# One 512-column matmul for two 256-column ones in the first expert product, tiles 57 to 127 of each expert layer

## The chip, the cores and the metric

The kernel runs on one core of a Trainium2 chip. The time is the device time of one launch, in microseconds (us), as a median of several executions; everything below is in us unless it says ns.

## What is computed

Two blocks of a small language model run over 256 tokens of width 1024, all in float32. The first block has two layers; each ends in a feed-forward stage with 16384 single-neuron experts (`peer_ffn`):

```python
# per block of 128 tokens; xb is tokens x 1024
q = (xb @ w_q).reshape(PEER_TOKEN_BLOCK, PEER_HEADS, 2, PEER_HALF)
s = jnp.einsum('thcd,hckd->thck', q, sub_keys).astype(jnp.float32)
# ... the 16 best of 128 x 128 experts for each of 8 heads: eidx, gate
h = jax.nn.gelu(jnp.einsum('thkd,td->thk', u[eidx], xb), approximate=False)
# ... then y = sum over heads and choices of gate * h * v[eidx]
```

The kernel does not gather experts. It computes gelu(u x) for all 16384 experts and all 256 tokens as a dense product, multiplies by a gate matrix that is zero where an expert was not chosen, and multiplies by v, densely again.

## The kernel before

**Precision.** A float32 product is made of three products of rounded operands (fp32r). Each operand is split into a high part (rounded) and a low part (the rest), and high x high, high x low and low x high are summed in PSUM. For a weight tile of 128 x 1024, ScalarE makes the high part (`round_tile`, the ACT row of line 3045) and VectorE the low part (`lower_tile`, line 1572); for the first 22 tiles of a layer GpSimd makes it. The inputs `hT[:, q, k, :]` are split once for the layer: q = 0 is high, q = 1 low; k counts eight slices of 128 of the width 1024.

**The first product.** Tile i (0 to 127) holds 128 experts of u. `hidden(i)` on TensorE waits for the split tile and for the bank (the Gelu of tile i - 4), and then does 8 x 3 matmuls of 256 columns (line 1069) into columns 0 to 255 of one of four PSUM banks. ScalarE's `hidden(i)` takes the Gelu of it into `hid[:, i % 3]` (line 3061), SyncE writes that to HBM (line 686) six tiles later in its queue, and it is read back (line 695) in the second product.

**The second product.** Tile n = 128 + v holds 128 rows of peer_v. VectorE multiplies the gates by the hidden values (`apply_gates`, line 2588), ScalarE and VectorE split the result (`weigh`, lines 3067 and 2592), and TensorE's `output(v, tb)` does 2 x 6 matmuls of 512 columns (line 1113) into banks 0 to 3. Banks 2 and 3 are also two of the banks of the first product, so the second half of `output(0, ...)` waits until the Gelu of tile 127 is done.

**The gates.** From tile 57 on the gate matrix is made beside the first product, in 32 groups: VectorE builds the one-hot operands (`onehots(g)`: lines 2575, 2576 and twice 2581), TensorE multiplies them behind tile 59 + 2g (`gates(g)`, line 1090, 12 matmuls), and ScalarE puts the result in place (line 3054). GpSimd adds the gate values by indirect DMA and then loads them back in 8 parts of 1 MB (line 830): the first two when its own work is done, which falls at about the 30th group, each later one when VectorE's `apply_gates` reaches a multiple of 16, the first of these at `apply_gates(0)`.

**What sets the order.** Each engine runs a list written by hand, in order, and the engines wait for one another on semaphores. The loops around the change, with i as the tile:

- ScalarE, step i: `round_tile(i + 3)`, which needs its load and the end of TensorE's tile i, since three split buffers exist; then `hidden(i)`; then the placing of a group, if TensorE made one behind tile i; from i = 125 on also `weigh(i - 125)`.
- VectorE, step i: `lower_tile(i + 3)`; at i = 57 the routes (`take_routes`, some small instructions); then `onehots(g)` for the group that is due behind tile i + 2, so at i = 57, 59, ... 119; from i = 124 on `weigh` and `apply_gates`.
- SyncE: `load(n)` waits until tile n - 3 is lowered; with the load of tile n it also issues the store of the hidden tile n - 6, and in the second product the reading back ahead of the load. A store waits for the Gelu of its tile.

Two such layers (peer0 and peer1) run one after the other in the program, with other mixers between.

## Time and profile before

| what | us |
|---|---|
| runs of the kernel | 2515.2, 2519.93, 2521.05; median 2519.93 |
| the profiled execution: device time | 2508.8 |
| its span, first to last instruction | 2506.7 |
| mean granted TensorE clock | 0.985 of full |
| TensorE busy in the span | 2408.6 (96%) |
| VectorE / ScalarE / GpSimd busy | 1720.6 / 1182.1 / 636.2 |
| first product of layer 0, tiles 57 to 127 | 458.5 to 687.8 |
| first product of layer 1, tiles 57 to 127 | 1397.7 to 1626.9 |

The timeline view gives one line for each instruction or merged run of equal ones: its start, how long it lasted, engine, source line, operation, output and input, and in brackets how long the engine had been idle before it and which work ended that. An instruction's row can overlap the next one on the same engine, so what one costs in a row of many is the distance from start to start. In the window view a clock of 1.00 is 2.4 GHz on TensorE and 0.50 is 1.2 GHz.

### The profile page before, as it was taken

What the parts mean: (1) busy time and instruction counts of PE and PEld (TensorE: products, weight loads), DVE (VectorE), ACT (ScalarE), POOL (GpSimd) and SP (SyncE); (2) the same over time, 40 slices, a digit from 0 to 9 for tenths busy, and PEclk for the clock granted to TensorE, in tenths of its full rate; (3) what the DMA queues carried; (4) which work ended last, traced back from release to release, by engine and by line L of the source; (5) the groups of instructions that cost most, each with busy time, mean ns of one, the idle gap of its engine ahead of it and who ended that gap; (6) DMA issues with size and microseconds to landing.
All of it is one profiled execution on the core that took longest, in us unless ns stands there. A gap on an engine that the chain in (4) does not pass through costs nothing.

```text
span 2506.7 us, 40353 instructions
## 1 busy us (share of the span) xinstructions
PE 2408.6 (96%) x15761; PEld 2183.1 (87%) x15761; DVE 1720.6 (69%) x2988; ACT 1182.1 (47%) x1745; POOL 636.2 (25%) x378
## 2 busy tenths in 40 slices
PE   7998999999999999978999999999999899999999
PEld 7867999999987788767999999988888788787997
DVE  6566699666666766756699666666666667655675
ACT  4444454544454455434454544454555554445433
POOL 0000387786400000010387777400000102000000
PEclk9999999999999999989999999999999999999999
DMA  7754589888988777572589888988877542244655
GB/s 261 234 166 152 183 229 226 220 203 202 261 267 272 263 258 242 167 266 80 183 230 229 215 207 203 260 268 271 276 259 241 183 128 91 83 128 127 185 164 173
DMA packets 245196, 517.26 MB, mean 206 GB/s; under 512 B 61712, under 2 KB 131344, under 8 KB 242448
## 3 DMA queue, kind: packets, MB, share of 16 engines
q1 hardware_dynamic: 197920, 473.46, 61.2%
q0 software_dynamic: 43776, 33.70, 6.9%
q10 hardware_dynamic: 3312, 7.53, 0.9%
q8 instruction: 125, 2.05, 0.3%
q14 instruction: 63, 0.52, 0.1%
HBM read 463.08 MB, written 51.51 MB: 205 GB/s over the span
## 4 chain that ended last, share of the span: by engine, by line
PE 84%; DVE 9%; ACT 3%; DMA 3%; issue 1%; ACTq 0%; SPq 0%; DVEq 0%
PE psum L1069 28%; PE psum L1113 26%; PE psum L867 21%; DVE rounded L1572 3%; PE psum L1090 2%; PE psum L1231 1%; DMA sb<-in_peer_v 1%; ACT rounded L2662 1%; DMA sb<-in_ret_w_in 1%; PE psum L1050 1%; PE psum L999 1%; DVE sb L1607 0%; ACT rounded L3045 0%; DVE sb L1628 0%; PE psum L1197 0%
## 5 line engine op out<-in xcount | busy, mean ns | idle before, releaser
L1572 DVE TENSOR_TENSOR rounded<-sb,rounded 128x1024 fp32r<-128x1024 f32 (+3 forms) x748 | 877.3, 1175 | 600.2 <-ACT rounded L3045 372.2
L3045 ACT ACTIVATE rounded<-sb 128x1024 fp32r<-128x1024 f32 x512 | 543.1, 1061 | 737.1 <-PE psum L1069 351.2
L1069 PE MATMUL psum<-rounded 128*128 128x256 f32 x6144 | 752.8, 284 | 0.0
L1069 PEld LDWEIGHTS psum<-rounded 128*128 128x128 f32 x6144 | 740.6, 192 | 0.0
L1113 PE MATMUL psum<-rounded,weights 128*128 128x512 f32 x3072 | 700.6, 390 | 5.7 <-DVE weights L2592 5.3
L1113 PEld LDWEIGHTS psum<-rounded,weights 128*128 128x128 f32 x3072 | 576.8, 188 | 128.9 <-DVE rounded L1572 5.0
L867 PE MATMUL psum<-rounded 128*128 128x256 f32 (+1 forms) x3924 | 592.0, 312 | 33.2 <-DVE rounded L1572 21.0
L867 PEld LDWEIGHTS psum<-rounded 128*128 128x128 f32 x3924 | 541.1, 194 | 80.6 <-DVE rounded L1572 22.4
L822 POOL DMA_INDIRECT gates<-sb x256 | 470.8, 1839 | 139.8 <-issue 91.7
L2662 ACT ACTIVATE rounded<-sb 128x1024 fp32r<-128x1024 f32 (+4 forms) x280 | 265.8, 955 | 404.1 <-PE psum L867 266.1
L813 POOL TENSOR_TENSOR rounded<-sb,rounded 128x1024 fp32r<-128x1024 f32 x44 | 109.1, 2486 | 250.9 <-ACT rounded L3045 250.4
L830 POOL DMA_DIRECT2D sb<-gates x16 | 8.7, 545 | 486.4 <-DVE sb L2588 478.0
L2588 DVE TENSOR_TENSOR sb<-sb 128x256 f32<-128x256 f32 x256 | 107.2, 419 | 0.8 <-DMA sb<-hidden 0.7
L2592 DVE TENSOR_TENSOR weights<-sb,weights 128x256 fp32r<-128x256 f32 x256 | 107.1, 418 | 0.0
L3067 ACT ACTIVATE weights<-sb 128x256 fp32r<-128x256 f32 x256 | 102.7, 401 | 8.3 <-DVE sb L2588 8.1
L3061 ACT ACTIVATE sb<-psum 128x256 f32<-128x256 f32 x256 | 93.2, 364 | 0.1
L2581 DVE TENSOR_TENSOR halves<-halves,small 128x768 bf16<-128x768 bf16 x128 | 65.8, 555 | 2.2
L806 POOL DMA_DIRECT2D gates<-sb x32 | 17.2, 540 | 195.0 <-PE psum L867 194.7
L867 PE MATMUL psum<-rounded,hid_parts 128*128 128x512 f32 x264 | 60.1, 389 | 0.0
L867 PEld LDWEIGHTS psum<-rounded,hid_parts 128*128 128x128 f32 x264 | 49.4, 188 | 10.3 <-DVE rounded L1572 0.2
L1090 PE MATMUL psum<-halves 128*128 128x128 bf16 x768 | 55.5, 220 | 1.3 <-DVE halves L2581 1.3
L867 PE MATMUL psum<-rounded,memory_hi_lo 128*128 128x512 f32 x192 | 48.0, 406 | 3.8 <-DVE rounded L1572 3.4
(396 smaller groups left out, 1469.5 us busy)
## 6 DMA issues: line engine op xcount, KB each, us to landing
sb<-in_u_turned SPq DMA_DIRECT2D x256, 512.0 KB
sb<-in_peer_v SPq DMA_DIRECT2D x256, 512.0 KB
hidden<-sb SPq DMA_DIRECT2D x256, 128.0 KB
sb<-hidden SPq DMA_DIRECT2D x256, 128.0 KB, 4.4
sb<-in_ret_w_in SPq DMA_DIRECT2D x48, 512.0 KB
sb<-in_ffn_w_up SPq DMA_DIRECT2D x40, 512.0 KB
gates<-sb POOLq DMA_DIRECT2D x32, 512.0 KB, 6.5
sb<-in_peer_w_q SPq DMA_DIRECT2D x32, 512.0 KB
```

The lines of the kernel that those rows point to most:

```text
L813: gp.tensor_tensor(ring_lo[:, n % SPLIT, :], ring[:, n % RING, :], ring_hi[:, n % SPLIT, :].bitcast(F32), ALU.subtract).then_inc(pool_spli ...
L822: gp.indirect_dma_start(gates_kept[l], bass.IndirectOffsetOnAxis(place[:, hd, k:k + 1], 0), a["ijg"][:, 2, 0, hd, k:k + 1], None, compute_ ...
L867: mm = pe.matmul(o, a[p], b[q], start=(first and i == 0), stop=(last and i == 2), skip_group_check=True)
L1069: mm = pe.matmul(ps(bank, 1)[:, 0:T], u[p][:, k * P:(k + 1) * P], hT[:, q, k, :], start=(k == 0 and w == 0), stop=(k == KD - 1 and w == 2))
L1090: mm = pe.matmul(ps(4 + buf, 1)[:, q * P:(q + 1) * P], ij_onehot[:, buf, 1, q, :], gate_onehot[:, buf, p, q // 2, :, q % 2], start=(q == 0 ...
L1113: mm = pe.matmul(ps(2 * tb + c, 1), tile_w[:, buf, p, tb * P:(tb + 1) * P], v[q][:, c * BANK:(c + 1) * BANK], start=(i == 0 and w == 0), s ...
L1572: vec.tensor_tensor(ring_lo[0:k, part, 0:wide], ring[0:k, slot, 0:wide], ring_hi[0:k, part, 0:wide].bitcast(F32), ALU.subtract).then_inc(c ...
L2588: vec.tensor_tensor(G[:, :, i, :], G[:, :, i, :], by_half(hid_back[:, i % 4, :]), ALU.mult).then_inc(*own.mark(multiplied))
L2592: vec.tensor_tensor(by_half(tile_w[:, i % 3, 1, :]), G[:, :, i, :], by_half(tile_w[:, i % 3, 0, :]).bitcast(F32), ALU.subtract).then_inc(* ...
L2662: act.activation(ring_hi[0:k, n % SPLIT, 0:wide], ring[0:k, n % RING, 0:wide], ACT.Copy).then_inc(tile_hi, 1)
L3045: act.activation(ring_hi[:, n % SPLIT, :], ring[:, n % RING, :], ACT.Copy).then_inc(tile_hi, 1)
L3067: act.activation(by_half(tile_w[:, i % 3, 0, :]), G[:, :, i, :], ACT.Copy).then_inc(weights_hi, 1)
```

## The change

For tiles 57 to 127 of both layers TensorE multiplies the high weights by the high and the low inputs in one matmul of 512 columns, which fills the whole bank: columns 0 to 255 hold high x high, 256 to 511 high x low. The low weights times the high inputs are added to the first half as before. Then there are two halves to be added. ScalarE copies the second half to `hid` (this stands where the Gelu stood), VectorE adds the first half to it (`add_halves(i)`, right behind `lower_tile(i + 3)` in its step i), and ScalarE takes the Gelu of `hid` in place at the head of its step i + 1, ahead of `round_tile`.

```diff
+WIDE_FROM = 57
...
 # TensorE, hidden(i)
                     for k in range(KD):
+                        if i >= WIDE_FROM:
+                            pe.matmul(ps(bank, 1).rearrange("p (q t) -> p q t", q=2), u[0][:, k * P:(k + 1) * P], hT[:, :, k, :],
+                                      start=(k == 0), stop=(k == KD - 1), skip_group_check=True)
+                            mm = pe.matmul(ps(bank, 1)[:, 0:T], u[1][:, k * P:(k + 1) * P], hT[:, 0, k, :], start=False,
+                                           stop=(k == KD - 1), skip_group_check=True)
+                            continue
                         for w, (p, q) in enumerate(((0, 0), (0, 1), (1, 0))):
...
 # VectorE, vec_peer
+                wide_before = peers_before[phase] * (NK - WIDE_FROM)
+
+                def add_halves(i):
+                    vec.wait_ge(half_kept, wide_before + i - WIDE_FROM + 1)
+                    vec.tensor_tensor(hid[:, i % 3, :], ps(HIDDEN_BANKS[i % 4], 1)[:, 0:T], hid[:, i % 3, :], ALU.add).then_inc(
+                        *own.mark(halves_added))
...
                 for i in range(TURN_AFTER - 2, 2 * NK):
                     if i + 3 < 2 * NK:
                         lower_tile(first_u + i + 3)
+                    if WIDE_FROM <= i < NK:
+                        add_halves(i)
...
 # ScalarE, act_peer
                     act.wait_ge(chunks_done, first_u + i + 1)
-                    act.activation(hid[:, i % 3, :], ps(HIDDEN_BANKS[i % 4], 1)[:, 0:T], ACT.Gelu).then_inc(gelu_done, 1)
+                    if i >= WIDE_FROM:
+                        act.activation(hid[:, i % 3, :], ps(HIDDEN_BANKS[i % 4], 1)[:, T:], ACT.Copy).then_inc(half_kept, 1)
+                    else:
+                        act.activation(hid[:, i % 3, :], ps(HIDDEN_BANKS[i % 4], 1)[:, 0:T], ACT.Gelu).then_inc(gelu_done, 1)
+
+                def gelu(i):
+                    act.wait_ge(halves_added, wide_before + i - WIDE_FROM + 1)
+                    act.activation(hid[:, i % 3, :], hid[:, i % 3, :], ACT.Gelu).then_inc(gelu_done, 1)
...
                 for i in range(2 * NK):
+                    if WIDE_FROM < i <= NK:
+                        gelu(i - 1)
                     if i + 3 < 2 * NK:
                         round_tile(first_u + i + 3)
```

How the change puts the instructions in order is shown at two places. The first is VectorE between two groups of one-hots, in the middle of the stretch. Before (line 1572 is `lower`, 2575 to 2581 are `onehots`):

```order
L1572 TENSOR_TENSOR rounded<-sb,rounded 128x1024 x2
L2575 TENSOR_TENSOR halves<-doubled,small 128x512
L2576 TENSOR_TENSOR halves<-small 128x512
L2581 TENSOR_TENSOR halves<-halves,small 128x3x256 x2
L1572 TENSOR_TENSOR rounded<-sb,rounded 128x1024 x2
```

With the change (line 1580 is `lower`, 2459 the new addition, 2590 to 2596 `onehots`):

```order
L1580 TENSOR_TENSOR rounded<-sb,rounded 128x1024
L2459 TENSOR_TENSOR sb<-psum,sb 128x256
L1580 TENSOR_TENSOR rounded<-sb,rounded 128x1024
L2459 TENSOR_TENSOR sb<-psum,sb 128x256
L2590 TENSOR_TENSOR halves<-doubled,small 128x512
L2591 TENSOR_TENSOR halves<-small 128x512
L2596 TENSOR_TENSOR halves<-halves,small 128x3x256 x2
```

An addition now stands behind each lowering and ahead of the one-hots. The second place is ScalarE at the end of the first product (tiles 126, 127 and the first two of the second product). Before (3045 is `round_tile`, 3061 the Gelu, 3067 `weigh`):

```order
L3045 ACTIVATE rounded<-sb 128x1024
L3061 ACTIVATE sb<-psum 128x256
L3067 ACTIVATE weights<-sb 128x256
L3045 ACTIVATE rounded<-sb 128x1024
L3061 ACTIVATE sb<-psum 128x256
L3067 ACTIVATE weights<-sb 128x256
L3045 ACTIVATE rounded<-sb 128x1024
L3067 ACTIVATE weights<-sb 128x256
L3045 ACTIVATE rounded<-sb 128x1024
```

With the change (3064 is `round_tile`, 3081 the copy of a half, 3087 the Gelu, 3093 `weigh`):

```order
L3087 ACTIVATE sb<-sb 128x256
L3064 ACTIVATE rounded<-sb 128x1024
L3081 ACTIVATE sb<-psum 128x256
L3093 ACTIVATE weights<-sb 128x256
L3087 ACTIVATE sb<-sb 128x256
L3064 ACTIVATE rounded<-sb 128x1024
L3081 ACTIVATE sb<-psum 128x256
L3093 ACTIVATE weights<-sb 128x256
L3087 ACTIVATE sb<-sb 128x256
L3064 ACTIVATE rounded<-sb 128x1024
L3093 ACTIVATE weights<-sb 128x256
```

The Gelu of a tile has moved behind the next tile's place in the list: the last one, of tile 127, now stands behind the rounding of tile 130 and the `weigh` of 2. There are no more table loads on ScalarE than before.

## Rows read from the trace of the kernel before

**Rows 1.** The page: the chain by line; the group of the second product's matmuls.

```profile
PE psum L1069 28%; PE psum L1113 26%; PE psum L867 21%; DVE rounded L1572 3%; PE psum L1090 2%; PE psum L1231 1%; DMA sb<-in_peer_v 1%; ACT rounded L2662 1%; DMA sb<-in_ret_w_in 1%; PE psum L1050 1%; PE psum L999 1%; DVE sb L1607 0%; ACT rounded L3045 0%; DVE sb L1628 0%; PE psum L1197 0%
...
L1113 PE MATMUL psum<-rounded,weights 128*128 128x512 f32 x3072 | 700.6, 390 | 5.7 <-DVE weights L2592 5.3
```

**Rows 2.** Timeline of TensorE in the stretch: start, length, line, what, count.

```profile
546.13 0.87 PE L1090 MATMUL psum<-halves 128*128 128x128 bf16 x12
546.80 5.99 PE L1069 MATMUL psum<-rounded 128*128 128x256 f32 x48
552.63 0.87 PE L1090 MATMUL psum<-halves 128*128 128x128 bf16 x12
```

**Rows 3.** Timeline of ScalarE at the same time.

```profile
546.38 1.06 ACT L3045 ACTIVATE rounded<-sb 128x1024 fp32r<-128x1024 f32 x1 [1.55 <-PE psum L1069]
```

**Rows 4.** Timeline of VectorE at the same time.

```profile
547.47 1.23 DVE L1572 TENSOR_TENSOR rounded<-sb,rounded 128x1024 fp32r<-128x1024 f32 x1 [1.65 <-ACT rounded L3045]
548.62 0.42 DVE L2575 TENSOR_TENSOR halves<-doubled,small 128x512 bf16<-128x512 bf16 x1
...
549.67 1.03 DVE L2581 TENSOR_TENSOR halves<-halves,small 128x768 bf16<-128x768 bf16 x2
```

**Rows 5.** Groups by form: a VectorE addition of 256 columns from PSUM.

```profile
L1982 DVE TENSOR_TENSOR sb<-psum,sb 128x256 f32<-128x256 f32 x2 | 0.8, 415 | 0.0
```

**Rows 6.** Timeline in the second product, ScalarE waiting for VectorE.

```profile
785.72 0.42 DVE L2588 TENSOR_TENSOR sb<-sb 128x256 f32<-128x256 f32 x1
...
786.05 1.22 DVE L1572 TENSOR_TENSOR rounded<-sb,rounded 128x1024 fp32r<-128x1024 f32 x1
786.17 0.42 ACT L3067 ACTIVATE weights<-sb 128x256 fp32r<-128x256 f32 x1 [0.37 <-DVE sb L2588]
786.49 1.04 ACT L3045 ACTIVATE rounded<-sb 128x1024 fp32r<-128x1024 f32 x1
```

**Rows 7.** Timeline at the first group of gates: VectorE, TensorE.

```profile
466.96 1.03 DVE L2581 TENSOR_TENSOR halves<-halves,small 128x768 bf16<-128x768 bf16 x2
...
467.90 2.35 DVE L1572 TENSOR_TENSOR rounded<-sb,rounded 128x1024 fp32r<-128x1024 f32 x2
468.05 0.87 PE L1090 MATMUL psum<-halves 128*128 128x128 bf16 x12 [0.64 <-DVE halves L2581]
```

**Rows 8.** Timeline of TensorE: last group, last tiles, first of the second product.

```profile
669.75 0.87 PE L1090 MATMUL psum<-halves 128*128 128x128 bf16 x12
...
687.78 1.55 PE L1113 MATMUL psum<-rounded,weights 128*128 128x512 f32 x6
689.51 4.82 PE L1113 MATMUL psum<-rounded,weights 128*128 128x512 f32 x20 [0.18 <-ACT sb L3061]
```

**Rows 9.** The chain of waits, in order of time: a load without a gate part.

```profile
457.79 3.96 DMA sb<-in_u_turned
```

**Rows 10.** Timeline: two loads (SP), the roundings (ACT) that waited, a gate part.

```profile
665.85 0.33 SPq L675 DMA_DIRECT2D sb<-in_u_turned  x1
...
673.90 1.06 ACT L3045 ACTIVATE rounded<-sb 128x1024 fp32r<-128x1024 f32 x1 [2.07 <-DMA sb<-in_u_turned]
...
682.35 0.53 POOL L830 DMA_DIRECT2D sb<-gates  x1 [17.99 <-DVE sb L2588]
...
684.63 2.07 SPq L675 DMA_DIRECT2D sb<-in_peer_v  x1
...
692.67 1.06 ACT L3045 ACTIVATE rounded<-sb 128x1024 fp32r<-128x1024 f32 x1 [3.00 <-DMA sb<-in_peer_v]
```

**Rows 11.** Timeline of SyncE: the load of tile 130 and what goes before it.

```profile
680.75 0.32 SPq L686 DMA_DIRECT2D hidden<-sb  x1
...
681.75 0.34 SPq L675 DMA_DIRECT2D sb<-in_peer_v  x1
```

**Rows 12.** TensorE after an idle gap; the window behind it (last: clock, DMA share, GB/s).

```profile
1137.32 2.91 PE L927 MATMUL psum<-sb 128*128 128x128 f32 x16 [3.42 <-DVE sb L2023]
...
1138.00:1141.00 3.00, 3.00 (x15) 2.82 (x14) 1.23 (x1) 0.73 (x1) 0.00 (x0) 0.53 0.00 0
```

More of the change, by code:

```diff
@@ L413, in build @@
         gelu_done, multiplied = sem("gelu_done"), sem("multiplied")
+        half_kept, halves_added = sem("half_kept"), sem("halves_added")
         hid_stored = [sem(f"hid_stored{n}") for n in range(3)]
@@ L3039, in act_peer @@
                 d0, base, G = experts_before[phase], gates_before[phase], a["G"]
+                wide_before = peers_before[phase] * (NK - WIDE_FROM)
                 def round_tile(n):
```

## The prediction

> **What bounds the kernel now.** I read the chain of waits by line first: nearly all of it is TensorE's, 28% of the span the first expert product and 26% the second [rows 1]. Then the timeline of the stretch that the change touches. TensorE's rows close up: 24 matmuls of 256 columns take 2.90 us (48 take 5.80), the 12 of a group 0.71, and a pair of tiles with its group comes every 552.63 - 546.13 = 6.50 us with no idle time [rows 2]. ScalarE is idle for 1.55 us before it rounds a tile and VectorE for 1.65 us before it lowers it [rows 3, 4]. So both seem to have room, and each matmul saved seems to count. What the reader has to look for is in which order that room is used: rounding, lowering, one-hots and the Gelu wait on each other.
>
> **What TensorE saves.** A matmul of 256 columns costs 0.121 us from start to start, one of 512 columns 700.6 / 3072 = 0.228 [rows 1, 2]. A tile goes from 24 x 0.121 = 2.90 to 8 x (0.228 + 0.121) = 2.79, 0.11 less. Columns and operands multiplied are the same; what goes is eight times the part of a matmul that isn't columns, 0.121 - 256 / 2.4 GHz = 14 ns. Over 142 tiles that is 16 us of TensorE's work, the whole upper bound of the gain at this rate. The Trainium skill ("TensorE: Matmul & The Clock Gate", the section on 56 against 53.3 ns) puts the fixed part of a matmul at about 2.5 ns; by that the saving would be 0.02 us a tile and 3 us in all. The rows here show 14 ns, and the sum goes by them.
>
> **What the change adds.** Per tile one copy (beside other work: ScalarE does it behind the rounding while VectorE lowers), one addition on VectorE and one Gelu ahead of the next rounding. The last two lie in a loop. Follow one pair of steps, i with one-hots and i + 1 without, from start to start:
>
> - lowering, then addition: 1.15 (547.47 to 548.62) [rows 4]
> - addition to the start of the Gelu that waits for it: 0.45, as 785.72 to 786.17 for a VectorE operation of the same size [rows 6]
> - Gelu to rounding: 0.32 (786.17 to 786.49) [rows 6]
> - rounding to lowering: 1.09 (546.38 to 547.47) [rows 3, 4]
> - lowering to the second addition: 1.15
> - addition to one-hots: 0.33 (785.72 to 786.05) [rows 6]
> - one-hots to the next lowering: 1.05 + 0.94 = 1.99 [rows 4, 7]
>
> The sum is 6.48 us per pair. In the step with one-hots the Gelu and the rounding (0.32 + 1.09) lie beside the one-hots; in the other step nothing covers them. TensorE would need 2 x 2.79 + 0.71 = 6.29. So **the loop of ScalarE and VectorE becomes the bound**, and the pair costs 6.48 against 6.50 now. The gain of 0.22 a pair turns into a wait of TensorE for the one-hots, about 0.2 us ahead of each group. It starts at once, since the first group already finds TensorE waiting 0.64 us for its one-hots [rows 7]; the three cheaper tiles ahead only lengthen that, and the addition of tile 57 delays it by 0.33. From the first group to the last there are 31 pairs: 31 x 0.02 = 0.6 to 0.8 gained, 0.33 lost, **0.5 us earlier** at the last group.
>
> The addition reads PSUM, which no 256-column row in the stretch does; the nearest takes 415 ns and the same without PSUM 420 [rows 5, 6], so it has its price. The Trainium skill ("VectorE: DVE Perf Modes", the section on the TRN2 errata) gives a VectorE operation out of PSUM 62 cycles of 0.96 GHz more than one out of SBUF. By it, as an estimate, each addition costs 65 ns more, which would be 6.61 a pair and some 4 us a layer; these rows show no such difference. What stays open is the sum of seven steps and two hand-overs, which I bound at 0.1 us a pair either way: 3 us a layer.
>
> **The end of the first product.** Here the loop is shorter, as there are no one-hots: 1.15 + 0.45 + 0.32 + 1.09 = 3.01 us a tile, where TensorE needs 2.79 (now 2.90). What counts is the Gelu of tile 127, because the second half of the first output waits for it: its banks are those of the last tiles. Now that Gelu is on time: the second half starts at 689.51, 19.76 us behind the last group, with 0.18 idle [rows 8]. With the change the Gelu stands in step 128, behind the rounding of tile 130, its lowering and the addition. From the end of the last one-hots it is 1.15 + 0.45 to the Gelu of tile 120, 7 x 3.01 to that of tile 127 and 0.42 for it: 23.1 us. That is **3.4 us later** than 19.76. TensorE's own work in between is 0.71 + 6 x 2.79 + 6 x 0.228 = 18.8, so it stands idle for at least 4.3 us.
>
> **Loads that come into the loop.** Two roundings now arrive late without harm: one waits 2.07 us for a load issued 8.05 us earlier (665.85 to 673.90), while the first gate parts move [rows 10]. TensorE has tiles in hand then. In the new loop a rounding has to be on time; I count **1 us** (0 to 2). The second is worse. The load of tile 130 goes out at 681.75, 0.6 us ahead of the gate part of 682.35, and is in time [rows 10, 11]; the next, issued 2.3 us behind it, takes 8.04 us (684.63 to 692.67) [rows 10]. SyncE issues the store of a hidden tile ahead of the load, by 681.75 - 680.75 = 1.0 us [rows 11], and the store waits for the Gelu. With t the start of lowering tile 127, the Gelu of tile 124 is done at t + 1.15 + 0.45 + 0.42 = t + 2.0 and the load goes out at t + 3.0; the gate part, released by the first `apply_gates` as now, at t + 2.2. So the load falls behind it. Rounding 130 would be due at t - 1.09 + 3 x 3.01 = t + 7.9. With 4 us to land, as without a gate part [rows 9], it is there in time; with 8 it comes at t + 11, 3.1 us late, and the Gelu of tile 127 hangs on it. I take **2 us**, nearer to the row with a gate part.
>
> **The clock.** TensorE is then idle for 4 to 7 us. After 3.42 us of idleness (before 1137.32) the granted clock was 0.53 from 1138 to 1141, the lower of its two levels, 1.2 GHz, nearly throughout [rows 12]. From 1137.32 that is 3.7 us at about half speed, 1.7 us lost, and some more until it is back: **2.1 us** (0 to 2.5).
>
> **Sum.** Per layer - 0.5 + 3.4 + 1 + 2 + 2.1 = 8.0 us, twice 16. On the profiled execution that is 2508.8 + 16 = 2525; the median of the runs shown stands 11 us above it, 2519.93, so **2536 us**. The second product itself isn't touched: it is TensorE's, idle 5.7 us in all [rows 1], and starts late as it is. The copy and the second Gelu are each 0.4 us where ScalarE is idle for 1.55 [rows 3], except at the head of a step, which is counted. The later stores delay SyncE's next load only at the end, counted too. The skipped Gelu of tile i - 4, for which a bank waits, has three tiles of time.
>
> **Rivals.**
>
> - *The loop is longer than its steps* (slower still). Two more waits per tile could each cost something. At 6.6 a pair the last group is 3.7 us later than I say, the tail 0.5. Per layer 12, together 2544. For it: such sums tend to miss small hand-overs. Additions slower out of PSUM than out of SBUF would do it too, by 0.06 us each. Against: the steps are from start to start, waits included, and [rows 5, 6] show no slower addition. Chance 0.22, of which 0.07 for the additions. That is what the section on the TRN2 errata in the Trainium skill ("VectorE: DVE Perf Modes") would make of it.
> - *Only the tail's plain delay* (no change). The load of tile 130 lands in time, the roundings are not late, the clock holds. Per layer 3.4 - 0.5 = 2.9, 2526 in all. Against it speak the loads of 8 us and the clock after the gap. Chance 0.18.
> - *The loop isn't the bound* (faster). If VectorE and ScalarE overlap more than these rows show and a pair takes under 6.29, TensorE keeps its 0.22 a pair: 6.7 us at the last group, with 0.3 lost at the start. The loop then arrives at the end with about 2 us in hand, and TensorE waits some 2 there, which leaves 5 to 6 us a layer: 2508. It decides at 0.19 us less in seven steps; lowering alone, twice, would have to lose 8%. Nothing in the rows is so loose. Chance 0.07.
> - *My forecast*, 0.53.
>
> A measurement of this kernel can tell about 0.3%, 7.5 us, from no change. Faster by more takes the third rival, 0.07. Within it lie most of the second and the low edge of mine: 0.2. Slower is the rest, 0.73. The range takes in 3 us a layer for the pair and the ends of loads and clock: below, 2.9 - 3 = 0 a layer, 2520; above, 8 + 3.6 + 1.1 + 1.3 = 14 a layer, 2548.
>
> **What would show it.** Group to group should be 6.48 us (between 6.4 and 6.6), with TensorE idle about 0.2 ahead of each group, released by VectorE's one-hots. ScalarE's Gelu should follow VectorE's addition directly, its rounding no longer wait for TensorE. At the start of the second product TensorE should stand idle for 4 to 7 us, released by the Gelu on ScalarE, with a clock of 0.5 behind it. If groups come every 6.29, the loop was wrong; if TensorE isn't idle ahead of the second product, the tail was.

## The result, and the profile after

| | before | with the change |
|---|---|---|
| median of 6 runs each, same measurement | 2512.23 us | 2531.61 us |
| lowest to highest | 2507.26 to 2521.05 | 2524.51 to 2533.69 |
| ratio, 95% interval | | 1.0070 (1.0047 to 1.0093) |
| span of the profiled execution | 2506.7 us | 2522.7 us |
| mean granted clock of TensorE in it | 0.985 | 0.984 |

The kernel became slower by 19 us; the two profiled executions, one of each kernel, are 16.0 apart. The forecast was 16 us more, or 2536 from a median of 2519.93; in this measurement the kernel before stands 7.7 us lower than that, at 2512.23, so the fair comparison is 16 against 19 us, or 1.0064 against 1.0070. One execution of either kernel lies up to 9 us from its own median, so the exact 16.0 is in part chance.

The page of the kernel with the change: its size, busy times, the chain by engine and by line, and two groups.

```profile
span 2522.7 us, 38365 instructions
...
PE 2405.8 (95%) x14625; PEld 2117.6 (84%) x14625; DVE 1762.6 (70%) x3130; ACT 1226.7 (49%) x1887; POOL 632.7 (25%) x378
...
PE 67%; DVE 21%; ACT 5%; DMA 3%; issue 2%; ACTq 0%; SPq 0%; DVEq 0%
PE psum L1121 26%; PE psum L869 22%; PE psum L1077 13%; DVE rounded L1580 9%; ACT rounded L3064 3%; DVE halves L2596 2%; DVE sb L2459 2%; DVE halves L2591 1%; PE psum L1239 1%; DMA sb<-in_peer_v 1%; DMA sb<-in_u_turned 1%; DVE halves L2590 1%; ACT rounded L2679 1%; DMA sb<-in_ret_w_in 1%; PE psum L1052 1%
...
L1121 PE MATMUL psum<-rounded,weights 128*128 128x512 f32 x3072 | 702.9, 391 | 19.2 <-ACT sb L3087 14.4
```

Read it beside [rows 1]. There the first product was 28% of the chain in one line, L1069. Now only its unchanged tiles (L1077, 13%) are TensorE's. From tile 57 on the chain runs through lowering (L1580), rounding (L3064), one-hots (L2590 to L2596) and addition (L2459). That is the loop of the forecast, in the chain's own words. The busy share of VectorE went from 69% to 70% only: the loop isn't seen in it. The group of the second product (L1121) tells what the end costs: its idle time rose from 5.7 to 19.2 us, 14.4 of it released by the Gelu (L3087), its busy time from 700.6 to 702.9. Together 15.8 of the 16.0 us.

Timeline of TensorE with the change, in the stretch of [rows 2] and at the end of the first product [rows 8], with the same place in layer 1.

```profile
544.92 0.86 PE L1098 MATMUL psum<-halves 128*128 128x128 bf16 x12
...
546.03 0.40 PE L1071 MATMUL psum<-rounded 128*128 128x512 f32 x1
546.27 0.28 PE L1073 MATMUL psum<-rounded 128*128 128x256 f32 x1
546.39 0.40 PE L1071 MATMUL psum<-rounded 128*128 128x512 f32 x1
...
551.43 0.87 PE L1098 MATMUL psum<-halves 128*128 128x128 bf16 x12
...
667.85 0.87 PE L1098 MATMUL psum<-halves 128*128 128x128 bf16 x12
...
695.73 94.64 PE L1121 MATMUL psum<-rounded,weights 128*128 128x512 f32 x408 [6.75 <-ACT sb L3087]
...
1640.40 4.99 PE L1121 MATMUL psum<-rounded,weights 128*128 128x512 f32 x11 [7.63 <-ACT sb L3087]
```

The pair shown takes 6.51. The mean of all 31 pairs, from 467.16 to 667.85, is 6.474. The second half starts 27.88 us behind the last group instead of 19.76. In a wide tile a step k has one matmul of 512 columns and one of 256. This one takes 0.24 + 0.12 us (546.03, 546.27, 546.39), so 0.36, where the forecast had 0.349; this will matter.

Timelines of VectorE, then of ScalarE, in the loop and, for ScalarE, at the end of the first product.

```profile
547.77 1.23 DVE L1580 TENSOR_TENSOR rounded<-sb,rounded 128x1024 fp32r<-128x1024 f32 x1 [1.43 <-ACT rounded L3064]
548.91 0.42 DVE L2459 TENSOR_TENSOR sb<-psum,sb 128x256 f32<-128x256 f32 x1
549.25 0.42 DVE L2590 TENSOR_TENSOR halves<-doubled,small 128x512 bf16<-128x512 bf16 x1
...
550.35 1.03 DVE L2596 TENSOR_TENSOR halves<-halves,small 128x768 bf16<-128x768 bf16 x2
551.29 1.22 DVE L1580 TENSOR_TENSOR rounded<-sb,rounded 128x1024 fp32r<-128x1024 f32 x1
```

```profile
549.36 0.42 ACT L3087 ACTIVATE sb<-sb 128x256 f32<-128x256 f32 x1 [0.87 <-DVE sb L2459]
549.69 1.05 ACT L3064 ACTIVATE rounded<-sb 128x1024 fp32r<-128x1024 f32 x1
...
692.49 1.06 ACT L3064 ACTIVATE rounded<-sb 128x1024 fp32r<-128x1024 f32 x1 [2.12 <-DMA sb<-in_peer_v]
...
695.17 0.42 ACT L3087 ACTIVATE sb<-sb 128x256 f32<-128x256 f32 x1 [1.05 <-DVE sb L2459]
```

Waits by engine and line with the change, from the first group to the last of layer 0: us in total, times, longest.

```profile
ACT sb L3087 <- DVE sb L2459: 85.9, 62, 3.7
DVE rounded L1580 <- ACT rounded L3064: 44.5, 31, 1.5
...
PEld psum L1098 <- DVE halves L2596: 7.2, 31, 0.3
```

Each engine stands idle for the other: ScalarE's Gelu for the addition, VectorE's lowering for the rounding behind that Gelu. Neither waits for TensorE any more, as they did in [rows 3, 4]. TensorE's weight load waits 0.23 us ahead of each group for the one-hots. The last two rows of ScalarE's timeline are the late load of tile 130 and the Gelu of tile 127, for which TensorE waits until 695.73.

Windows of the same trace behind that gap; the granted clock is the third number from the end.

```profile
695.00:697.00 2.00, 1.27 (x3) 1.11 (x4) 0.81 (x3) 0.42 (x1) 0.00 (x0) 0.50 0.29 102
697.00:699.00 2.00, 2.00 (x6) 1.51 (x6) 0.00 (x0) 0.28 (x1) 0.00 (x0) 0.50 0.88 254
699.00:701.00 2.00, 2.00 (x9) 1.59 (x8) 1.19 (x2) 1.09 (x2) 0.00 (x0) 0.82 0.38 139
701.00:703.00 2.00, 2.00 (x11) 1.62 (x10) 0.71 (x3) 0.94 (x1) 0.00 (x0) 1.00 0.46 119
```

Where the 16.0 us are, by milestones of TensorE in the two traces (us, after minus before):

| stretch | layer 0 | layer 1 |
|---|---|---|
| start of the first product to the first group | +0.29 | +1.02 |
| first group to last (31 pairs) | -1.01 | -0.75 |
| last group to the second half of the first output | +8.12 | +8.82 |
| from there to the last 24 matmuls of the product | -1.13 | +1.51 |
| sum | +6.27 | +10.60 |

16.9 in all; the rest of the program gave 0.9 back. The stretch from the last group to the second half, 16.9 us over both layers, is the whole loss; the other rows cancel.

### The profile page after: what moved, and what is told of

Read it like the earlier page. It is cut to its first block, busy times and chain, and to the rows that moved or that the text cites. A ratio compares the mean times of both kernels' runs of the same rounds, so it can differ in the third digit from the quotient of the medians.

```text
span 2522.7 us, 38365 instructions
## 1 busy us (share of the span) xinstructions
PE 2405.8 (95%) x14625; PEld 2117.6 (84%) x14625; DVE 1762.6 (70%) x3130; ACT 1226.7 (49%) x1887; POOL 632.7 (25%) x378
## 3 DMA queue, kind: packets, MB, share of 16 engines
q8 instruction: 117, 1.92, 0.3%
## 4 chain that ended last, share of the span: by engine, by line
PE 67%; DVE 21%; ACT 5%; DMA 3%; issue 2%; ACTq 0%; SPq 0%; DVEq 0%
PE psum L1121 26%; PE psum L869 22%; PE psum L1077 13%; DVE rounded L1580 9%; ACT rounded L3064 3%; DVE halves L2596 2%; DVE sb L2459 2%; DVE halves L2591 1%; PE psum L1239 1%; DMA sb<-in_peer_v 1%; DMA sb<-in_u_turned 1%; DVE halves L2590 1%; ACT rounded L2679 1%; DMA sb<-in_ret_w_in 1%; PE psum L1052 1%
## 5 line engine op out<-in xcount | busy, mean ns | idle before, releaser
L1580 DVE TENSOR_TENSOR rounded<-sb,rounded 128x1024 fp32r<-128x1024 f32 (+3 forms) x748 | 876.7, 1174 | 571.9 <-ACT rounded L3064 344.3
L3064 ACT ACTIVATE rounded<-sb 128x1024 fp32r<-128x1024 f32 x512 | 540.9, 1056 | 515.9 <-PE psum L1121 281.8
L1121 PE MATMUL psum<-rounded,weights 128*128 128x512 f32 x3072 | 702.9, 391 | 19.2 <-ACT sb L3087 14.4
L1121 PEld LDWEIGHTS psum<-rounded,weights 128*128 128x128 f32 x3072 | 579.0, 189 | 143.0 <-issue 18.0
L869 PEld LDWEIGHTS psum<-rounded 128*128 128x128 f32 x3924 | 540.0, 194 | 81.7 <-DVE rounded L1580 21.8
L1071 PE MATMUL psum<-rounded 128*128 128x512 f32 x1136 | 409.7, 403 | 0.1
L1077 PE MATMUL psum<-rounded 128*128 128x256 f32 x2736 | 328.8, 283 | 0.0
L1077 PEld LDWEIGHTS psum<-rounded 128*128 128x128 f32 x2736 | 328.4, 192 | 0.0
L1073 PE MATMUL psum<-rounded 128*128 128x256 f32 x1136 | 318.1, 280 | 0.0
L1071 PEld LDWEIGHTS psum<-rounded 128*128 128x128 f32 x1136 | 213.4, 188 | 51.4 <-DVE rounded L1580 2.6
L1073 PEld LDWEIGHTS psum<-rounded 128*128 128x128 f32 x1136 | 214.6, 189 | 0.0
L3087 ACT ACTIVATE sb<-sb 128x256 f32<-128x256 f32 x142 | 59.3, 418 | 193.6 <-DVE sb L2459 193.6
L2596 DVE TENSOR_TENSOR halves<-halves,small 128x768 bf16<-128x768 bf16 x128 | 65.8, 555 | 2.2
```

Of the source, the lines that this page charges most:

```text
L869: mm = pe.matmul(o, a[p], b[q], start=(first and i == 0), stop=(last and i == 2), skip_group_check=True)
L1071: pe.matmul(ps(bank, 1).rearrange("p (q t) -> p q t", q=2), u[0][:, k * P:(k + 1) * P], hT[:, :, k, :], start=(k == 0), stop=(k == KD - 1) ...
L1073: mm = pe.matmul(ps(bank, 1)[:, 0:T], u[1][:, k * P:(k + 1) * P], hT[:, 0, k, :], start=False, stop=(k == KD - 1), skip_group_check=True)
L1077: mm = pe.matmul(ps(bank, 1)[:, 0:T], u[p][:, k * P:(k + 1) * P], hT[:, q, k, :], start=(k == 0 and w == 0), stop=(k == KD - 1 and w == 2))
L1121: mm = pe.matmul(ps(2 * tb + c, 1), tile_w[:, buf, p, tb * P:(tb + 1) * P], v[q][:, c * BANK:(c + 1) * BANK], start=(i == 0 and w == 0), s ...
L1580: vec.tensor_tensor(ring_lo[0:k, part, 0:wide], ring[0:k, slot, 0:wide], ring_hi[0:k, part, 0:wide].bitcast(F32), ALU.subtract).then_inc(c ...
```

## The experiments

All twelve keep the rest of the kernel. Theories: the forecast's (the loop binds at 6.48; the end of the product costs the time), against "the loop is longer than its steps", "the saving of TensorE is still there and counts" and "the clock or the loads alone". Each diff is against the kernel with the change, cut to its core. Medians of before on the same chip: 2512.32 us (24 runs) beside the first four, 2513.06 (23) beside the next four, 2513.8 (23) beside the last four.

### The end alone

```diff
+WIDE_TO = 122
-    if i >= WIDE_FROM:                 # TensorE, ScalarE
+    if WIDE_FROM <= i < WIDE_TO:
-    if WIDE_FROM <= i < NK:            # addition
+    if WIDE_FROM <= i < WIDE_TO:
-    if WIDE_FROM < i <= NK:            # gelu(i - 1)
+    if WIDE_FROM < i <= WIDE_TO:
```

> The change only up to the last group of gates: tiles 57 to 121 as in the change, tiles 122 to 127 with three matmuls of 256 columns and the Gelu straight from PSUM. Theory 1 (the loop of ScalarE and VectorE sets the pace to the last group, and the loss lies behind it, in the late Gelu of tile 127, its loads and the clock): pairs stay at 6.48 us, the second product starts 19.8 to 22 us behind the last group instead of 28, the clock stays at 1.00 there, and the time is 0 to 4 us above the kernel before, some 16 below the change. Theory 2 (the wide matmul or the added work slows the whole stretch): the time stays near the change, 12 us or more above before.

Measured: 2513.98 us (12 runs), ratio to before 1.0004 (0.9993 to 1.0015). By its timeline of TensorE the second half of layer 0 starts at 689.01, 19.77 us behind the last group at 669.24, where before has 19.76; in layer 1 it is 20.01. The pair stayed at 6.467. So six tiles of 71 carry the whole loss, and the loop over the other 65 costs nothing that can be measured.

### The loop: its order, and an addition more

The Gelu behind the next rounding instead of ahead of it:

```diff
-    if WIDE_FROM < i <= NK:
+    if i == NK:
         gelu(i - 1)
     if i + 3 < 2 * NK:
         round_tile(first_u + i + 3)
+    if WIDE_FROM < i < NK:
+        gelu(i - 1)
```

> The change with one instruction moved: ScalarE takes the Gelu of tile i - 1 behind the rounding of tile i + 3 instead of ahead of it (the last Gelu, of tile 127, stays at the head of step 128). Theory 1: this opens the loop, so TensorE sets the pace, 6.29 us a pair instead of 6.48, some 6 us a layer at the last group, with no idle time ahead of the groups. At the end the last Gelu still hangs on the rounding of tile 130 and its load, so an idle gap of 3 to 7 us stays there and the clock falls. Total 2 to 6 us above before, 12 to 15 below the change. Theory 2 (matmuls or memory set the pace): 6.48 or more stays.

Measured: 2524.04 us (7 runs), 1.0047 (1.0031 to 1.0064). The pair fell to 6.413. Timeline of ScalarE in that kernel, in the loop and at the end:

```profile
547.20 1.06 ACT L3064 ACTIVATE rounded<-sb 128x1024 fp32r<-128x1024 f32 x1 [1.47 <-PE psum L1073]
...
687.91 1.06 ACT L3064 ACTIVATE rounded<-sb 128x1024 fp32r<-128x1024 f32 x1 [4.23 <-DMA sb<-in_peer_v]
```

The rounding waits for TensorE again, as before the change: the loop is open. Yet the kernel is 11.7 us above before, where 2 to 6 were expected, and nearer to the change than to before. Two things explain that. The pair stayed 0.12 us above the expected 6.29, which over 31 pairs and two layers is 7.6 us. And the rounding of tile 130, with its wait for a load (4.23 us here), stands ahead of the last Gelu as it does in the change; the second half starts 25.94 and 24.79 us behind the last group.

A second addition of 256 columns per tile, its result used by nothing, in the kernel with the change and in the one with the Gelu moved:

```diff
     vec.wait_ge(half_kept, ...)
+    vec.tensor_tensor(ps(HIDDEN_BANKS[i % 4], 1)[:, T:], hid[:, i % 3, :], hid[:, i % 3, :], ALU.add)
```

> The change with one more VectorE operation of 256 columns ahead of each addition (0.34 us from start to start; its result lands in the half of the bank that is already copied out and is not used). If VectorE's operation lies in a loop that sets the pace, a pair grows by twice 0.34, from 6.48 to 7.15 us, and a tile behind the last group by 0.34: 21 + 3 us a layer, 2.5 to 4 tenths of them not absorbed anywhere, so 45 to 50 us above the change. If VectorE has room, as its busy share of 70% suggests, less than 5 us.

> The same extra VectorE operation in the kernel with the Gelu behind the rounding. There the loop is open and TensorE sets 6.41 us a pair, while VectorE is busy for about 5.6 of them, so the extra work should cost nothing up to the last group and 0.3 to 1 us a layer behind it: within 4 us of the kernel with the Gelu behind the rounding, 10 to 16 above before. If VectorE's amount of work counts and not its place in the loop, it costs 40 us here as well.

Measured: 2574.24 us (4 runs), 1.0238 (1.0219 to 1.0257), with the change's order; 2523.09 us (10 runs), 1.0038 (1.0025 to 1.0050), with the Gelu moved. Against the change on the same chip (2527.39, below) the first costs 46.9 us for 142 additions, 0.33 us each, which is the distance from one such operation's start to the next (548.91 to 549.25). The second is 9.3 us above before, a little under the 10 to 16 expected, and no slower than the same kernel without the extra addition (1.0047). Waits by engine and line of the first kernel, from the first group to the last of layer 0 (us in total, times, longest), and one of its groups of gates on TensorE:

```profile
ACT sb L3088 <- DVE sb L2460: 106.4, 62, 4.1
...
PE psum L1098 <- DVE halves L2597: 20.3, 31, 1.6
```

```profile
676.40 0.87 PE L1098 MATMUL psum<-halves 128*128 128x128 bf16 x12 [0.56 <-DVE halves L2597]
```

The pair is 7.18, and now TensorE itself is idle ahead of each group. In the other kernel it is 6.413, as without the addition: the same VectorE work costs all of itself in the one order and nothing in the other. This is the test of the loop.

### TensorE's own share

The matmuls of the change without the second sum: no addition, the Gelu taken from PSUM at its old place. The product of high weights and low inputs is missing from the result.

```diff
-    if WIDE_FROM <= i < NK:
-        add_halves(i)
...
-    if i >= WIDE_FROM:
-        act.activation(hid[...], ps(...)[:, T:], ACT.Copy).then_inc(half_kept, 1)
-    else:
-        act.activation(hid[...], ps(...)[:, 0:T], ACT.Gelu).then_inc(gelu_done, 1)
+    act.activation(hid[...], ps(...)[:, 0:T], ACT.Gelu).then_inc(gelu_done, 1)
...
-    if WIDE_FROM < i <= NK:
-        gelu(i - 1)
```

> The matmuls of the change alone: no copy, no addition, the Gelu straight from columns 0 to 255. It leaves out the product of high weights and low inputs in tiles 57 to 127 (it is computed and thrown away). Theory 1: what TensorE saves is 0.11 us a tile, and nothing else is in the way: 6.29 us a pair, 15 us below the kernel before, a ratio of 0.994. Theory 2 (a 512-column matmul that reads the inputs from two places, or writes the whole bank, is slower than 0.228 us): less than 8 us below.

Measured: 2510.13 us (12 runs), 0.9987 (0.9976 to 0.9998), 2.2 us below before where 15 were expected. The pair is 6.413 and not 6.29. The timeline of TensorE in this kernel shows why, and a line of ScalarE's near the end of layer 1 where the rest went.

```profile
546.45 0.40 PE L1071 MATMUL psum<-rounded 128*128 128x512 f32 x1
...
547.15 0.40 PE L1071 MATMUL psum<-rounded 128*128 128x512 f32 x1
```

```profile
1608.70 1.06 ACT L3062 ACTIVATE rounded<-sb 128x1024 fp32r<-128x1024 f32 x1 [3.80 <-DMA sb<-in_u_turned]
```

From 546.45 to 547.15 there are two k's, 0.35 each. The pair went from 6.507 to 6.413: TensorE saves 0.05 us a tile, not 0.11. And in layer 1 the second half starts 21.9 us behind the last group; this rounding (3.80 us) and five others wait for their loads there.

The same without alternating widths, eight matmuls of 512 columns and then eight of 256, again without the second sum (this diff is against the kernel with the matmuls alone):

```diff
     for k in range(KD):
         pe.matmul(ps(bank, 1)..., u[0][:, k * P:(k + 1) * P], hT[:, :, k, :], ...)
-        mm = pe.matmul(ps(bank, 1)[:, 0:T], u[1][:, k * P:(k + 1) * P], hT[:, 0, k, :], ...)
+    for k in range(KD):
+        mm = pe.matmul(ps(bank, 1)[:, 0:T], u[1][:, k * P:(k + 1) * P], hT[:, 0, k, :], ...)
```

> The kernel with the matmuls alone, and in each tile first the eight matmuls of 512 columns, then the eight of 256; like that kernel it leaves out the product of high weights and low inputs of tiles 57 to 127. There a pair took 6.41 us where 0.228 and 0.121 a matmul give 6.29. If the change of width from one matmul to the next costs the missing 0.06 us a tile, a pair takes 6.29 here. If it is the input read from two places, 8 KB apart, a pair stays at 6.41.

Measured: 2503.61 us (6 runs), 0.9961 (0.9946 to 0.9976). The pair is 6.347. Timeline of TensorE:

```profile
544.39 2.09 PE L1071 MATMUL psum<-rounded 128*128 128x512 f32 x8
546.31 1.12 PE L1079 MATMUL psum<-rounded 128*128 128x256 f32 x8
547.26 2.00 PE L1071 MATMUL psum<-rounded 128*128 128x512 f32 x8
549.10 1.11 PE L1079 MATMUL psum<-rounded 128*128 128x256 f32 x8
550.06 0.87 PE L1100 MATMUL psum<-halves 128*128 128x128 bf16 x12
```

Eight narrow ones take 0.95 and eight wide ones 1.84: 2.79 a tile, the forecast's number. Of the 0.12 us a pair that TensorE's saving fell short (6.41 against 6.29), grouping brings back 0.066. The rest is in the group of gates. Its 12 matmuls take 0.67 (550.06 to the next row at 550.73), and the first eight wide ones behind a group take 1.92 (544.39 to 546.31) instead of 1.84. So a group costs 0.67 + 0.08 = 0.75, where the forecast had 0.71. Before the change it is the same: 0.67 for the 12 (546.13 to 546.80 in [rows 2]) and, from start to start, 0.08 more in the first matmul behind them. That leaves 5.75 for 48 matmuls, 2.88 a tile and not 2.90. The expected choice between 6.29 (change of width) and 6.41 (inputs read from two places) came out between the two: the change of width is half of the difference, and next to nothing is left for the reading.

The reverse: the sum in two halves kept, the wide matmul replaced by two narrow ones, so that TensorE saves nothing.

```diff
-    pe.matmul(ps(bank, 1)..., u[0][:, k * P:(k + 1) * P], hT[:, :, k, :], ...)
+    for q in range(2):
+        pe.matmul(ps(bank, 1)[:, q * T:(q + 1) * T], u[0][:, k * P:(k + 1) * P], hT[:, q, k, :], ...)
```

> The change with its 512-column matmul split again in two of 256, one into each half of the bank: TensorE's work is that of the kernel before, the copy, the addition and the late Gelu are those of the change. Theory 1: TensorE's saving is worth nothing in the change, since the loop sets the pace at 6.48 where TensorE needs 6.50. So this kernel stands within 3 us of the change, 16 to 22 above before, with 6.50 us a pair. Rival (TensorE's saving counts, and something else costs twice as much): 12 to 16 us above the change.

Measured: 2529.02 us (6 runs), 1.0064 (1.0048 to 1.0081), indistinguishable from the change. The pair is 6.507 against 6.474, so by the traces the wide matmul is worth 31 x 0.033 = 1 us a layer in the change, too little for the medians to show. The loss comes from the sum in two halves.

### The loads and the clock

The gate parts of the second product sent four of VectorE's `apply_gates` later (`multiplied` counts these):

```diff
-    gp.wait_ge(multiplied, experts_before[phase] + per * (n - 2) + 1)
+    gp.wait_ge(multiplied, experts_before[phase] + per * (n - 2) + 5)
```

> The change, with the gate parts from the third on loaded four tiles of the second product later, so that the load of tile 130 goes out ahead of the third part instead of 1 us behind it. If that load's lateness is in the loop as predicted, the rounding of tile 130 no longer waits (2.1 and 3.0 us in the change), the second product starts 25 to 26 us behind the last group instead of 28, and the time is 4 to 6 us below the change. If the wait was not on the path, nothing moves.

Measured: 2523.90 us (6 runs), 1.0043 (1.0030 to 1.0055). Timeline of ScalarE, then of TensorE, end of the first product of layer 0:

```profile
669.13 1.06 ACT L3064 ACTIVATE rounded<-sb 128x1024 fp32r<-128x1024 f32 x1 [1.30 <-DMA sb<-in_u_turned]
...
686.88 0.42 ACT L3087 ACTIVATE sb<-sb 128x256 f32<-128x256 f32 x1 [1.05 <-DVE sb L2459]
...
689.87 0.42 ACT L3087 ACTIVATE sb<-sb 128x256 f32<-128x256 f32 x1 [1.05 <-DVE sb L2459]
```

```profile
693.42 6.92 PE L1121 MATMUL psum<-rounded,weights 128*128 128x512 f32 x19 [4.51 <-ACT sb L3087]
```

With the gate part out of the way the load of tile 130 is in time, and the plain loop is left: one Gelu every 2.99 us, the second half 23.99 and 23.59 us behind the last group, TensorE idle for 4.51 and 4.33 us. The forecast's plain delay was 23.1. Against 27.88 and 28.58 that is 3.9 and 5.0 us sooner (25 to 26 us behind the last group was expected). What the edit did is the rounding of tile 130: it waited 2.12 and 3.01 us in the change, and here it doesn't wait. The earlier rounding, with the load behind the first two gate parts, waited less here too (1.30 us, and 0.19 in layer 1, instead of 3.06 and 2.87). The edit leaves those parts alone, so that share is the difference of one execution from another; the change run again shows it as well (below). In the median 1.0043 stands beside 1.0060 to 1.0070 of the change; the intervals overlap, the milestones don't.

The clock kept up by 26 matmuls of 512 columns into a free bank while TensorE waits (extra work, its result unused):

```diff
     if i == 0 and tb == 1:
+        pe.wait_ge(gates_placed, base + GROUPS)
+        for _ in range(26):
+            pe.matmul(ps(4, 1), tile_w[:, 0, 0, 0:P], v[0][:, 0:BANK], start=True, stop=True, ...)
         pe.wait_ge(gelu_done, d0 + NK)
```

> The change, with 26 matmuls of 512 columns into an unused bank, 5.9 us of work whose result nobody reads, in TensorE's gap ahead of the second half of the first output. If the clock after the gap costs 2.1 us a layer as predicted, the granted clock stays 1.00 there and the time falls by 3 to 5 us against the change, with the second half starting as late as before. If the clock costs nothing, the time stays.

Measured: 2529.15 us (12 runs), 1.0053 (1.0036 to 1.0069). Timeline of TensorE in that kernel:

```profile
688.82 6.05 PE L1121 MATMUL psum<-rounded,weights 128*128 128x512 f32 x26
695.12 5.10 PE L1125 MATMUL psum<-rounded,weights 128*128 128x512 f32 x21 [0.24 <-ACT sb L3091]
```

In its windows the clock is 1.00 from 687 to 699 in place of 0.50, and the first 21 matmuls take 5.10 us, as before the change. The group of the second product fell from 702.9 busy to 701.4. But the second half can't start sooner. From there to the last 24 matmuls of the product, layer 1 takes 341.8 us instead of 344.4: 2.6 us less, the forecast's price and a little more. Layer 0 takes 350.4 instead of 347.4. It lost the gain in two waits for weighed tiles, 1.78 and 3.36 us (0.67 and 2.43 in the change), and the clock fell behind the longer one. Windows behind that wait: the kernel before (idle for 2.29 us until 875.56), the change (2.43 us, until 882.16) and this kernel (3.36 us, until 881.80).

```profile
876.00:878.00 2.00, 2.00 (x6) 1.52 (x6) 2.00 (x4) 1.56 (x3) 0.00 (x0) 0.50 0.18 18
...
882.00:884.00 2.00, 1.84 (x8) 1.57 (x9) 2.00 (x5) 1.37 (x2) 0.00 (x0) 1.00 0.00 0
...
882.00:884.00 2.00, 2.00 (x5) 1.58 (x6) 2.00 (x4) 1.54 (x3) 0.00 (x0) 0.50 0.00 0
```

The kernel before pays for a fall of the clock there too, and the change happens not to. The median of this kernel is not the 3 to 5 us below the change that were expected. The price of the clock shows in the traces, layer by layer, and not in the medians.

### The two edits together, and the change again

Narrow tiles from 122 on and the Gelu behind the rounding:

> Both edits on the change: the Gelu of tile i - 1 behind the rounding of tile i + 3, and tiles 122 to 127 as before the change. If the loop and the late last Gelu are the whole loss, only TensorE's saving is left, which the matmuls alone showed as 6.41 us a pair instead of 6.50: 3 us a layer at the last group, no idle gap of more than 1 us ahead of the second product, and 2 to 7 us below the kernel before. If something else in the change costs time, it stands above the kernel before.

Measured: 2509.59 us (12 runs), 0.9985 (0.9973 to 0.9996), 3.5 us below before. The pair is 6.413, and layer 0 has no gap (0.19 us); in layer 1 TensorE waited 1.97, more than the 1 us allowed.

Both edits and the grouped matmuls:

> A version meant to beat both: Gelu behind the rounding, tiles 122 to 127 as before the change, and in tiles 57 to 121 the eight matmuls of 512 columns ahead of the eight of 256. With the grouped matmuls a pair took 6.35 us; 31 pairs and a few tiles save 5 us a layer against 6.50. Expected 6 to 11 us below the kernel before, a ratio of 0.9955 to 0.9975, 2 to 5 us below the same without grouping.

Measured: 2508.03 us (12 runs), 0.9973 (0.9961 to 0.9985): 5.8 us below before, just short of the 6 to 11 expected, and 19 below the change. It does all of the work, and its ratio is the lowest of those that do. The pair is 6.347. Timeline of ScalarE at the end of layer 1:

```profile
1616.67 1.06 ACT L3067 ACTIVATE rounded<-sb 128x1024 fp32r<-128x1024 f32 x1 [4.10 <-DMA sb<-in_peer_v]
```

31 x (6.506 - 6.347) = 4.9 us a layer were saved in the pairs, 10 in all, and waits like this (4.10, then 2.73) let TensorE stand idle for 5.81 us ahead of the second half there (1.03 in layer 0). In this trace it is loads, not engines, that take back part of the gain.

The kernel of the change once more, beside the last three:

> The change itself once more, on the same chip as the others of this group: 14 to 22 us above the kernel before, 6.48 us a pair, an idle gap of 6 to 8 us ahead of the second half of the first output.

Measured: 2527.39 us (4 runs), 1.0060 (1.0040 to 1.0080), 13.6 us above before, its gaps 7.90 and 7.92 us. The pair is 6.465 in layer 0 and 6.483 in layer 1, and the second half starts 27.16 and 27.19 us behind the last group. The early rounding waited 1.03 us in layer 0 and not at all in layer 1, the rounding of tile 130 waited 3.42 and 3.89.

## Why the prediction was right, point by point

**The loop binds, at 6.48 us a pair: right.** Measured 6.474 and 6.482. By steps, forecast and measured: lowering to addition 1.15, 1.14; addition to Gelu 0.45, 0.45 (548.91 to 549.36); Gelu to rounding 0.32, 0.33; rounding to lowering 1.09, 1.07 to 1.09; addition to one-hots 0.33, 0.34; one-hots to the next lowering 1.99, 2.04. In the pair shown they add up to its 6.5, the mean over all pairs is the forecast's 6.48. The additional work in a loop costs all of itself, in an open one nothing: 0.33 us an addition against 0.00. So "longer than its steps" falls. Its part about PSUM falls too: the addition out of PSUM took 416 ns as the mean of 142, like the 420 without PSUM in [rows 6]. By the section on the TRN2 errata in the Trainium skill ("VectorE: DVE Perf Modes") it would have been 65 ns more; this trace doesn't show it.

**TensorE's saving: the term that was mis-sized.** "A tile goes from 2.90 to 8 x (0.228 + 0.121) = 2.79" took both prices from stretches of one width, and the tile of before too high: [rows 2] has 0.67 for a group's 12 matmuls, not 0.71, and the first matmul behind them 0.08 longer, which makes a tile 2.88. Alternating, the tile costs (6.413 - 0.75) / 2 = 2.83 and a k 0.353; the upper bound was 142 x 0.05 = 7 us and not 16, and TensorE would need 6.41 a pair, not 6.29. The forecast's time didn't hang on it, because the loop stood above either. But TensorE's idle time ahead of a group, given as 0.2, is 6.48 - 6.41 = 0.07, too little for a row of its own; only the weight load shows a wait. And the rival "the loop isn't the bound" was drawn too strong: with an open loop it gives 1.0038 to 1.0047, not a gain. The Trainium skill ("TensorE: Matmul & The Clock Gate", the section on 56 against 53.3 ns) has 2.5 ns as the fixed part of a matmul, which gave 3 us in all. Measured is 7 alternating and, grouped, 142 x 0.08 = 11: between that rule and [rows 1, 2].

**0.5 us earlier at the last group: right in layer 0, not in layer 1.** The pairs gave 1.01 and 0.75, the start lost 0.29 and 1.02; forecast 0.6 to 0.8 and 0.33. So the last group is 0.72 us earlier in layer 0 and 0.27 later in layer 1. There TensorE waited 1.97 us for the first one-hots (0.64 before).

**The plain end, 3.4 us: right.** The kernel with later gate parts shows it nearly alone, 23.99 less a load's wait of 1.30 is 22.7, and 23.59 in layer 1; forecast 23.1.

**Loads, 1 + 2 us: the places right, the size too small.** Timeline and chain with the change: the first rounding behind the first gate parts, the load that it waited for (issued 659.04), the gate parts (657.43), and the load of tile 130 (685.25) behind its gate part (684.56).

```profile
669.31 1.06 ACT L3064 ACTIVATE rounded<-sb 128x1024 fp32r<-128x1024 f32 x1 [3.06 <-DMA sb<-in_u_turned]
...
1613.09 1.06 ACT L3064 ACTIVATE rounded<-sb 128x1024 fp32r<-128x1024 f32 x1 [2.87 <-DMA sb<-in_u_turned]
...
1637.15 1.06 ACT L3064 ACTIVATE rounded<-sb 128x1024 fp32r<-128x1024 f32 x1 [3.01 <-DMA sb<-in_peer_v]
```

```profile
657.43 1.17 POOL L832 DMA_DIRECT2D sb<-gates  x2 [3.46 <-DMA gates<-sb]
...
684.56 0.53 POOL L832 DMA_DIRECT2D sb<-gates  x1 [25.96 <-DVE sb L2603]
```

```profile
659.04 10.25 DMA sb<-in_u_turned
...
685.25 7.22 DMA sb<-in_peer_v
```

The waits were 3.06 + 2.12 in layer 0 and 2.87 + 3.01 in layer 1, 5.2 and 5.9 instead of 3. A load without a gate part took 3.96 [rows 9], the two here 10.25 and 7.22. The first term's bound of 2 us was too low for this execution. In the one of the change run again that wait was 1.03 and nothing, and the one for tile 130 was 3.42 and 3.89. So the first term varies from execution to execution between 0 and 3 us with the same program; the second lies at 2.1 to 3.9, at or above the forecast's 2. Why the first varies is open. 3.4 + 5.2 = 8.6 and 3.4 + 5.9 = 9.3 stand beside the measured 8.12 and 8.82; forecast 6.4.

**The clock, 2.1 us a layer: right at the gap, and then hidden by the rest of the product.** From 695.73 the windows give 0.6 + 1.0 + 0.4 = 2.0 us lost. The distances from start to start say the same: a matmul of the second product takes 0.227 us, and those behind the gap took 1.9 us more than that in layer 0 and 2.3 in layer 1. Yet the product as a whole was 1.13 us shorter in layer 0 and only 1.51 longer in layer 1. The rest is in its later waits. In layer 0 the waits and the lower clock behind them cost 6.5 us before and 3.6 with the change: the waits shrank from 4.3 to 3.1, and before the clock also fell behind the one that ended at 875.56 (0.50 from 876 to 878), some 1.7 us that the change doesn't pay. In layer 1 they cost 1.0 before and 0.3 with the change. The forecast took the second product as untouched; its later waits moved by up to 3 us. The group's busy time grew by 2.3 us over both layers, which is 1.9 + 2.3 less the 1.7, to within half a microsecond. Kernels with a gap of over 4 us in either layer lie between 702.3 and 704.8, those with no gap over 3 us or with the clock held between 700.3 and 701.9.

Against the forecast's 8.0 a layer stand 6.3 and 10.6. The loads were 2 to 3 us larger, the later waits, which the forecast left as they were, shrank by 3 and 0.7 us, and that the sum came to 16 is in part luck of these two. The upper end of the range has a slip that changes nothing: with the terms' own bounds (3 for the pair, 2 and 3.1 for the loads, 2.5 for the clock) it is 13.5 a layer and 2547, not 14 and 2548.

**The rivals.** "Only the tail's plain delay" falls by the loads and the clock: even with later gate parts, where the clock still falls, the kernel is 10.8 us above before, where this rival had 6. "Not slower" is excluded by the interval.

## What to carry to other kernels

Ask of an added operation not how busy its engine is but whether it closes a loop between two engines: here a second addition of 0.42 us a tile, on an engine 70% busy, cost 0.33 us each time in one order of ScalarE's program and nothing in the other. Look at the last turns of such a pipeline by themselves, since there the consumer takes up every late step at once: undoing 6 of 71 tiles took the whole loss away. And take the price of an instruction from a stretch with the same mix, or group by shape, before counting on it.

## What the runs showed of the hardware

- Matmuls of 512 and 256 columns in turn cost 0.353 us for one of each, in groups of eight 1.84 + 0.95 = 2.79, which is 0.349. The two kernels that differ in this order alone have pairs of tiles of 6.413 and 6.347 us: 0.066 over 16 such steps, 4 ns each.
- The first matmul behind a group's 12 small ones (bf16, 128 columns) takes 0.08 us longer than the next (1.92 us for eight of 512 columns instead of 1.84).
- A 512 KB tile load issued 0.7 to 1.6 us behind 1 MB gate parts of GpSimd took 7.22 and 10.25 us instead of 3.96. With the third gate part sent four `apply_gates` later the wait for the load of tile 130 went away, at no cost elsewhere that the traces show.
- After 6.75 us without work TensorE was at its lower level, 1.2 GHz (clock 0.50) for the next 4 us, read from the windows, and at 1.00 from 701 on; 26 filler matmuls kept it at 1.00 throughout. The fall cost 1.9 and 2.3 us behind the gaps of 6.75 and 7.63. Shorter waits in the middle of the product went both ways: behind 2.29 us of idleness it fell (0.50 from 876 to 878), behind 2.43 it stayed at 1.00.
